# Attention score units with both mask products first and the score products of the two row halves by turns

## What was changed

In a "k" unit both mask products (one per bank) are issued first, and then the eight score products alternate between the banks and so between rows 0 to 63 and rows 64 to 127. Before, the order was mask, four scores of the even bank, mask, four scores of the odd. In an "s" unit the loop over the four key tiles is now the outer one: for each, both mask products, then eight score products by turns. The products, their operands, their count, and the one semaphore at the end of the unit stay the same.

```diff
                         mask = Mn[:] if j == 16 else m_[:, j * 128:(j + 1) * 128]
                         for par in range(2):
-                            rows = slice(64 * par, 64 * par + 64)
                             e.matmul(bank[:, par, :], lhsT=mask, rhs=NB4[:].rearrange("p a b -> p (a b)"), start=True, stop=True)
-                            for i in range(4):
+                        for i in range(4):
+                            for par in range(2):
+                                rows = slice(64 * par, 64 * par + 64)
                                 ins = e.matmul(bank[:, par, i * 128:(i + 1) * 128], lhsT=KT[rows, j, i, :], rhs=q[rows, i, :],
                                                start=False, stop=True, skip_group_check=True)
                     else:
...
                         cs = slice(32 * b, 32 * b + 32)
-                        for par in range(2):
-                            rows = slice(64 * par, 64 * par + 64)
-                            for jj in range(4):
-                                j = 4 * gg + jj
-                                o = bank[:, par, jj * 128:(jj + 1) * 128]
-                                e.matmul(o.rearrange("p (i n) -> p i n", n=32), lhsT=m_[:, j * 128:(j + 1) * 128], rhs=NB4[:, :, cs], start=True, stop=True)
-                                for i in range(4):
-                                    ins = e.matmul(o[:, 32 * i:32 * i + 32], lhsT=KR[s % 2][rows, jj // 2, jj % 2, i, :], rhs=q[rows, i, cs],
+                        for jj in range(4):
+                            j = 4 * gg + jj
+                            o = [bank[:, par, jj * 128:(jj + 1) * 128] for par in range(2)]
+                            for par in range(2):
+                                e.matmul(o[par].rearrange("p (i n) -> p i n", n=32), lhsT=m_[:, j * 128:(j + 1) * 128], rhs=NB4[:, :, cs], start=True, stop=True)
+                            for i in range(4):
+                                for par in range(2):
+                                    rows = slice(64 * par, 64 * par + 64)
+                                    ins = e.matmul(o[par][:, 32 * i:32 * i + 32], lhsT=KR[s % 2][rows, jj // 2, jj % 2, i, :], rhs=q[rows, i, cs],
                                                    start=False, stop=True, skip_group_check=True)
```

## What the kernel has to compute

```python
def dsa_attend(q, iq, iw, qpos, k, v, ik, topk):
    s = jnp.einsum('bqhd,bsd->bqhs', iq, ik) * (IDX_DH ** -0.5)
    index_score = jnp.einsum('bqh,bqhs->bqs', iw, jax.nn.relu(s))
    limit = (qpos // CHUNK + 1) * CHUNK
    admissible = jnp.arange(L)[None, :] < limit[:, None]
    index_score = jnp.where(admissible[None], index_score, NEG)
    _, idx = lax.top_k(index_score, topk)                       # topk = 256
    kg, vg = gathered rows of k and v                           # 8 heads of 64
    logits = jnp.einsum('bqhd,bqkhd->bqhk', q, kg) * (ATT_DH ** -0.5)
    p = jax.nn.softmax(where(valid, logits, NEG), axis=-1)
    return jnp.einsum('bqhk,bqkhd->bqhd', p, vg)
```

## Where the time went without the edit

| | before |
|---|---|
| time, median of 3 runs | 2557.71 us (2554.95 to 2621.45) |
| span of the profiled execution, slowest core | 2555.5 us (core 3; all cores 2518.2 to 2555.5) |
| TensorE busy, whole span | 2019.5 us (79%), 13091 matmuls |
| VectorE, ScalarE, GpSimd busy | 39%, 36%, 35% |
| mean granted TensorE clock | 0.840 |
| weight loads of the score products (line 1564) | 1096 |

### One profiled run, no edit

How to read it: one execution, slowest core, us unless ns; L and a number is a source line. 1 busy time by engine, 2 the same in 40 slices (tenths; PEclk the granted TensorE clock), 3 DMA queues, 4 the chain that set the end, 5 groups by cost and what they waited for, 6 DMA issues and landing times.

```text
span 2555.5 us, 41913 instructions; the slowest of 8 cores (2518.2 to 2555.5 us)
## 1 busy us (share of the span) xinstructions
PE 2019.5 (79%) x13091; PEld 994.1 (39%) x13091; DVE 993.6 (39%) x1856; ACT 927.7 (36%) x1571; POOL 899.8 (35%) x1498
## 2 busy tenths in 40 slices
PE   1999999975588888436777878888755399999997
PEld 1545444432244444102233335533322155444443
DVE  0312431123244444237676664155432232253224
ACT  1221421111244444236676763366543121131111
POOL 1001441125266665345543432144453200152015
PEclk9999999988799999656677785565666599999999
DMA  9577468774688897521111125700011656534403
GB/s 169 90 125 122 114 129 143 122 166 130 139 183 186 177 181 141 105 71 50 37 50 50 33 58 123 146 32 32 28 46 48 163 103 114 90 120 107 75 17 100
DMA packets 215077, 262.91 MB, mean 103 GB/s; under 512 B 119871, under 2 KB 148292, under 8 KB 213582
## 3 DMA queue, kind: packets, MB, share of 16 engines
q0 software_dynamic: 54896, 112.75, 28.8%
q1 hardware_dynamic: 159966, 147.48, 19.7%
HBM read 302.65 MB, written 76.56 MB: 148 GB/s over the span
## 4 chain that ended last, share of the span: by engine, by line
PE 51%; POOL 11%; issue 10%; DVE 9%; DMA 8%; ACT 6%; SPq 4%; DVEq 0%; POOLq 0%; ACTq 0%
PE p_pA L653 13%; PE p_pB L659 12%; PE p_Gb L923 6%; PE p_pY L705 5%; PE p_P L1626 3%; DMA s_XR<-xin 2%; PE p_P L1562 2%; PE p_P L1564 2%; DMA s_BIG<-w_condP 2%; POOL s_XO L397 2%; ACT s_JA L1645 2%; POOL s_T L395 1%; PE p_Yc L1502 1%; ACT s_E L1652 1%; POOL s_T L1850 1%
## 5 line engine op out<-in xcount | busy, mean ns | idle before, releaser
L705 PE MATMUL p_pY<-s_WD,s_H 128*128 128x512 bf16 x1496 | 329.1, 381 | 17.4 <-DVE s_T L574 14.0
L558 DVE TENSOR_TENSOR s_H<-s_S,p_pB 128x512 bf16<-128x512 f32 (+1 forms) x220 | 133.3, 607 | 531.1 <-PE p_pB L659 521.2
L488 ACT ACTIVATE s_S<-p_pA 128x512 f32<-128x512 f32 (+1 forms) x220 | 117.2, 534 | 521.6 <-PE p_pA L653 521.6
L1722 DVE TENSOR_SCALAR_CACHE_REDUCE s_JD<-s_I,s_BS 128x256 bf16<-128x256 f32 (+14 forms) x270 | 235.9, 874 | 164.1 <-POOL s_BS L1816 154.9
L1645 ACT ACTIVATE s_JA<-s_I,s_BS 128x256 bf16<-128x256 f32 (+14 forms) x270 | 222.0, 822 | 136.8 <-POOL s_BS L1816 91.0
L1652 ACT ACTIVATE s_E<-p_P 128x1024 bf16<-128x1024 f32 x153 | 155.7, 1018 | 224.3 <-PE p_P L1564 153.7
L1562 PE MATMUL p_P<-s_NB,s_M 128*128 128x512 bf16 x272 | 139.9, 514 | 105.5 <-DVE s_M L1736 35.0
L705 PEld LDWEIGHTS p_pY<-s_WD,s_H 128*128 128x128 bf16 x1496 | 145.9, 98 | 193.1 <-issue 23.2
L653 PE MATMUL p_pA<-s_BIG 128*128 128x512 bf16 (+1 forms) x880 | 185.6, 355 | 9.6 <-ACT s_S L488 3.3
L653 PE MATMUL p_pA<-s_xmT,s_RING 128*128 128x512 bf16 (+1 forms) x880 | 181.4, 349 | 6.1 <-ACT s_xmT L465 4.3
L659 PE MATMUL p_pB<-s_BIG 128*128 128x512 bf16 (+1 forms) x880 | 181.3, 349 | 0.0
(11 more groups left out here) (203 smaller groups left out, 3089.6 us busy)
## 6 DMA issues: line engine op xcount, KB each, us to landing
s_BIG<-f1gu POOLq DMA_DIRECT2D x44, 512.0 KB, 7.4
s_RING<-f2gu POOLq DMA_DIRECT2D x44, 512.0 KB, 6.3
s_BIG<-w_condP POOLq DMA_DIRECT2D x36, 512.0 KB, 9.5
ct_scratch<-s_PO SPq DMA_DIRECT2D x40, 256.0 KB, 6.5
s_XR<-xin SPq DMA_DIRECT2D x17, 512.0 KB, 7.1
n_scratch<-s_NB SPq DMA_DIRECT2D x34, 256.0 KB, 2.3
xs_scratch<-s_XO SPq DMA_DIRECT2D x17, 512.0 KB, 3.6
s_TAB<-k_rtab SPq DMA_DIRECT2D x17, 512.0 KB, 6.9
```

The costliest lines, as they stand in the source:

```text
L488: e.activation(out=S[m % 2][:, 0:sn], in_=pA[m % 2][:, 0:sn], func=AF.Silu).then_inc(*hit(s + "_s", m))
L558: e.tensor_tensor(out=H[:, st[2], s0:s0 + sn], in0=S[m % 2][:, 0:sn], in1=pB[m % 2][:, 0:sn], op=ALU.mult).then_inc(*hit(s + "_h", m))
L705: ins = e.matmul(pY[half][:, :], lhsT=H[:, f, l0:l0 + 128], rhs=WD[:, f, half * 512:(half + 1) * 512], start=(f == 0), stop=(f == NFC - 1))
L1722: e.tensor_scalar(out=JD[:, 0:nk - na], in0=I[r % 3][:, na:nk], scalar1=BS[r % 3][:, 3:4], scalar2=None, op0=ALU.is_gt, op1=ALU.add, accum ...
```

## Forecast, written ahead of the run

The prediction took TensorE as the fullest engine of the third stage, 90% busy where attention is dense. Savings of 62 us and some 5 us made 67 us, two thirds of it real: 45 us, giving 2512 us, range 2478 to 2548.

## Measured

New time over old: 0.9866, so faster.

The changed kernel takes 2520.57 us (median of 6 runs) against 2558.23 us before (6 runs). The ratio is 0.9866, 95% interval 0.9831 to 0.9901: faster by 1.3%, about 34 us. (Runs in which the cores of one die ran longer at a lower clock are left out of all ratios and of all means over runs.)

What follows compares the result with a forecast made beforehand.

Steps and rivals of the forecast that it cites:

- a saving of TensorE time of 67 us: Third stage: 62 us of TensorE from 137 units at about 0.45 us each, plus some 5 us from 16 cache units.
- The halves run side by side: Third stage: products on different row halves overlap, as index scores do, two 64-row products of 512 columns within 0.55 us.
- They do so because they are issued by turns: Third-stage units: issued by turns, a unit's eight score products should take the time of four, 0.54 us at the low rate.
- The saving per unit: 137 third-stage units: 0.54 us less at the low rate, 0.33 at the high one, about 0.45 us on average.
- The cache units' 5 us: Third stage: the 16 cache units may add some 5 us of TensorE saving, as they wait for their keys.
- Two thirds of the saving show: Third stage: 45 of 67 us shorten the span, as TensorE's waits for others, 105.5 us ahead of mask products, grow.
- The clock stays as it is: Third stage: TensorE's granted clock, 0.58 where attention is dense, was taken as unchanged.
- The feared way: Third stage: more idle time brings the low clock throughout, over 100 us more, about 2610 us; slower by over 2%: chance 0.04.

## Afterwards

### Why the time came out near the forecast, though its terms did not

The forecast was 2512 us, from a saving of TensorE time of 67 us of which two thirds would show (45 us). The kernel took 2520.57 us against 2558.23 before (ratio 0.9866, interval 0.9831 to 0.9901), some 34 us less. The range held it, but the sum was near by luck: terms that were too small were multiplied by a share that was too large.

**The main cause** is that no mask product, which uses all 128 rows of the array, stands between the score products of the two row halves any more. That does two things. The halves' products run side by side: eight take 0.54 us at the low rate (1.2 GHz) where eight took twice 0.54. And TensorE changes between 128-row and 64-row products twice per unit instead of four times. With the masks first and the scores issued half by half, not by turns, the gain was the same: ratio 0.986 (0.9833 to 0.9886). The stage's granted clock rose with it, from 0.66 to 0.73, and what that added is in the gain too. With all scores kept on one half, so that only the switches go, the stage was 20 us shorter instead of 42: the switches and the side-by-side products are about half of the gain each.

**The halves run side by side: right.** The forecast read it from the index scores, two 64-row products of 512 columns in the time of one. With all scores on the same rows, by turns between the banks, eight took 0.96 us instead of 0.54, and the ratio was 0.9906. The Trainium skill, page "TensorEngine Tiling (Array Packing)", section Tiling Modes, says that different tiles can run weight loads and matmuls in parallel; the trace agrees, with pairs of products that start 4 ns apart and 107 ns from pair to pair.

**They do so because they are issued by turns: wrong.** The forecast took the order by turns as what makes the overlap. Issued four and four, they still started in pairs, 13 ns apart, and eight took 0.55 us. TensorE lets products of the free half go ahead while the other half's are queued. The trace of before, which could be read ahead of the change, shows that by itself. Where an index score unit follows a prompt unit there, its product on rows 0 to 63 starts among the four scores on rows 64 to 127 that were issued before it, 362 times over the eight cores and mostly 13 or 14 ns behind the first of the four. With all scores moved to rows 0 to 63 it is the index product on rows 64 to 127 that overtakes, 320 times. What held the two halves apart before was the mask product between them, which needs all rows. The records of the scores themselves don't name their half.

**The saving per unit was too small.** The forecast had 0.54 us at the low rate and 0.33 at the high one. The unit went from 2.16 to 1.53 us and from 1.29 to 0.86: 0.63 and 0.43 us (0.68 and 0.43 by the medians of all units with a value product behind them). The overlap alone is worth about 0.4 us at the low rate (four steps of up to 107 ns). The rest is the switches between 128-row and 64-row products, which the forecast never named. Two mask products start 426 ns apart, but from the second one to the first score 567 ns pass. From the last pair of scores to the next 128-row product it is 240 ns, where pairs are 107 ns apart. So the gaps at a switch are 141 and 133 ns longer, but the step behind the first pair is 81 instead of 107 ns, so that some 26 ns come back. Over a whole unit a switch comes to 0.11 to 0.125 us, in the kernel before (2.16 us, of which the products' own steps are 1.71) and in the changed one (1.53, of which 1.28). Two of four are gone. On the same rows, with only the switches saved, the unit took 1.96 us, 0.20 less than before (0.26 by the medians), and the stage was 20 us shorter. The Trainium skill, page "TensorEngine Tiling (Array Packing)", section Tiling Modes, says that a change of tiling mode drains TensorE; the trace agrees, with these gaps.

**The cache units' 5 us was too small.** They had been given little because they wait for keys. A unit fell from 3.50 to 2.09 us at the low rate (3.49 to 2.17 by the medians), as its 16 switches became 8 and its short products overlap. With all scores on the same rows, where only the switches go, the median was 2.59, so that the switches are 0.9 of it. Changed alone, the 16 units gave a ratio of 0.9935 (0.991 to 0.996), a stage 9 us shorter and a mean span of the cores 13.4 us shorter. With the prompt units alone changed, the ratio was 0.9889, the stage 26.5 us and the mean span 28.3 us shorter. The wait for keys did grow, from 19.5 to 35.1 us on core 3, but did not take all. The unit's end also frees its key buffer for the next load; that this is why something was left was not tested.

**Two thirds of the saving show: too much.** By the measured units the saving of TensorE is 137 times about 0.55 us plus 16 times about 1.3 us (1.32 at the low rate and 1.20 at the high one by the medians), an estimate of 95 us. The mean third stage went from 868.3 to 826.0 us, so 42 us or 44% came through. The waits took much of the rest, as the waits of TensorE on core 3 show after the change (us in total, times, longest):

```profile
PE p_P L1561 <- DVE s_M L1738: 42.2, 10, 15.2
PE p_P L1561 <- ACT s_E L1654: 41.1, 32, 4.6
PE p_P L1576 <- DMA s_KR<-ct_scratch: 35.1, 10, 8.7
PE p_P L1521 <- DVE s_R L1691: 31.5, 14, 5.4
```

Before, the same four waits (the mask from VectorE, the exponential, the cache keys, the index scores' reader) were 35.0, 29.8, 19.5 and 20.6 us. With all score products of the prompt units left out as well, an estimated 60 us of TensorE more, the mean stage was 816.0 us, 10 us shorter than with the change (17 us shorter than with the masks first alone). The waits are one reason for so little, the clock is another: TensorE's busy time fell by only 40 us, as the granted clock was 0.69 instead of 0.73. Set against the busy time, the return hardly changes: in every run the stage got shorter by 27% to 39% of what core 3's busy time had lost against the kernel before, and in this last step by 25% to 40%. TensorE is busy for 520 of 828 us in the changed stage, and its longest waits are for the threshold search's mask, the readers of the two PSUM pairs and the cache keys.

**The clock stays as it is: wrong, and on the good side.** The granted clock in the stage rose from 0.66 to 0.73 on core 3, though TensorE's busy share fell from 74% to 63%. The feared way, in which more idle time brings the low rate, did not come. The busy time fell by 125.5 us, about 30 more than the 95 of the units, and the faster clock is the likely place of those 30: products that the edit doesn't touch got shorter too, the value products from 226 to 217 ns on average and those that weigh the index scores (128 rows, 512 columns) from 531 to 502. Most of the rise doesn't need scores that run side by side: it stood at 0.71 with all scores on the same rows; with the prompt units alone it was 0.72, with the cache units alone 0.68. Why it rose is not settled, and how much of the 42 us it gave was not measured, as no run changes the clock alone. Without the scores the clock was lower again, 0.69, with busy time at 59%. The Trainium skill, page "TensorE: Matmul & The Clock Gate", Part 1, ties the full clock to recent activity of TensorE; the step from the changed kernel to the one without scores agrees, the step from before to the changed kernel goes the other way.

**Between stage and total, some us are chance.** The stage gained 42 us and the median time less. Cores reach the stage between 1,105 and 1,154 us with the same code ahead of it, and the slowest core of the profiled execution after the change was one that came late, at 1,153 us. The time is that of the slowest of eight cores. Averaged over the cores, in runs beside the kernel before, the same change took 40.4 us off the span (two runs against seven) and the masks first alone 39.1 us (four runs against six).

### What to carry to other kernels

Products that use half of TensorE's rows overlap with those of the other half, if no full-height product stands between them; so group the full-height ones first, and count each change between the two kinds as a cost of its own (0.11 to 0.125 us at the low rate here). Whether the two halves are then issued by turns matters little. Before you price such a saving, look at who will be waited for next: here less than half came through. And look at the clock beside the busy time: of the next 60 us taken from TensorE only 40 left its busy time, at a lower granted clock, and 10 to 17 the stage.

### What the runs showed of the hardware

- Score products issued four and four on the two halves still start in pairs, 13 ns apart (4 ns when issued by turns), at 107 ns from pair to pair at the low rate.
- A product on the free row half starts ahead of products of the other half that were issued before it: 362 times in the trace of before, mostly 13 or 14 ns behind the first of four.
- A switch between 128-row and 64-row products costs 0.11 to 0.125 us at the low rate (gaps of 567 and 240 ns where 426 and 107 stand without one, less some 26 ns in the step behind the first pair). For cache units with products of 32 columns eight such switches and the overlap together were 1.3 of 3.5 us by the medians, the switches 0.9 of it.
- The granted clock rose from 0.66 to 0.73 in a stage in which TensorE became less busy, and stood at 0.69 when its products were cut further. With the masks first and all scores on the same rows, where they don't overlap, it was 0.71.
